# A new order of one head's work in the attention block: transposes of the probabilities beside their own scores

## The chip, the cores and the metric

The kernel runs on one core of a Trainium2 chip. The metric is the device time of one launch in microseconds (us). The kernel before takes 1200.87 us, the median of three runs (1200.04 to 1202.19). TensorE does the matrix products and transposes, VectorE and ScalarE the elementwise work, GpSimd (POOL in the profile) the rest of it, and SyncE's queue issues transfers.

## The reference

A decoder of two layers serves a prompt of 512 tokens and 8 single sample tokens. All is float32. The change lies in layer 0, attention over 8 heads of width 128, and there in the part of the prompt:

```python
h = rmsnorm(x, norm_g)
q, k, v, g = jnp.split(h @ w_in, 4, axis=-1)
q = rope(rmsnorm(q.reshape(B, T, A_HEADS, A_HEAD_DIM), q_g), pos)
k = rope(rmsnorm(k.reshape(B, T, A_HEADS, A_HEAD_DIM), k_g), pos)
o = moba_attention(q, k_all, v_all, q_pos0).reshape(B, T, A_WIDTH)   # for the prompt: causal softmax(q k^T / sqrt(128)) v
return x + (o * jax.nn.silu(g)) @ w_out, k, v
```

The samples attend to 256 cached tokens and themselves in a later block. Layer 1 is an mLSTM with a projection of width 6144. Neither is touched.

## The kernel before

The program is a row of blocks: constants, `build_attention` (about 2 to 302 us), the samples' attention with the output projection, then layer 1. A block has one instruction stream for each engine. The streams are written by hand and meet by semaphores. Each engine works through its stream in order, so the order in the text sets the order of the work.

`build_attention` runs over 8 heads. The 512 tokens are four tiles t of 128. Head h uses buffer half j = h mod 2. For one head:

- `load_w` (SP) brings the head's columns of `w_in` in eight transfers. `cast_w` (ScalarE, L329) rounds them, a quarter at a time (i = 0 to 3), into `w_hi`. `split_w` (GpSimd, L450) subtracts to get the rest, `w_lo`, quarter by quarter, and waits for the cast and for the samples' products of the same quarter.
- `project(h, j, t)` (TensorE, L625) computes tile t of q, k, v and the gate g by 24 matmuls: 8 slices of the inner width, by hi x hi, lo x hi and hi x lo. For t = 0 it waits, pair of slices by pair of slices, for the split. `take_proj` (ScalarE, L339) copies the result into `raw`.
- `samples(h, j, turn)` (TensorE, L613) does the projection of the 8 samples, `take_smp` (ScalarE) and `smp_sum` (VectorE, L495 to L497) gather it. GpSimd's split and TensorE's samples of the next head wait for parts of these.
- `norm_rope` (VectorE, L525 to L543) normalises and rotates q and k of all tiles into `qk`, and makes the gate `sg` with `tanh` (ScalarE, L351). GpSimd's `rstd_qk` (L455) does a power in between.
- `turn_group(h, j, g)` (TensorE) transposes through two alternating PSUM banks `tr`: g = 0, 1, 2 are q, k and the gate (L637), g = 3 to 6 the probabilities of tiles 0 to 3 (L642), with 1, 2, 3 and 4 transposes. `take_tr` (ScalarE, L359 to L366) copies each out; group g waits until group g-2 has been copied.
- `scores(h, t)` (TensorE, L649) has two alternating banks, too. `softmax` (VectorE, L550 to L552) masks and finds the maximum, `exp` (ScalarE, L372) exponentiates, `norm_probs` (VectorE, L557, L558) scales.
- `values` (TensorE, L657) multiplies the transposed probabilities by v. `gate_o` (VectorE, L564) multiplies by the gate.

`step(h, j)` of TensorE, ScalarE and GpSimd and `head(h, j, turn)` of VectorE hold the order for one head. The heads overlap: while head h is in its transposes and scores, TensorE projects head h+1, and ScalarE and GpSimd cast and split the weights of head h+2. In the kernel before, TensorE's step is: projection tile 0 of h+1, probability transposes of h-1, projection tile 1, values of h-1, samples of h+2, q, k and gate transposes of h, projection tile 2, scores 0 and 1, projection tile 3, scores 2 and 3. Head 7 has no head to project: its probabilities are transposed right behind its scores.

Of the kernel before, what the change touches and what calls it, by code (L numbers as in the profile page):

```python
# [21 lines left out]
NT = SEQ // P  # L22
TT = NT + 1
A_HEADS, A_DIM = 8, 128
# [174 lines left out]
def build_attention(nc, c, io):  # L199

    with ExitStack() as ctx:
# [53 lines left out]
        def nth(t):  # L255

            return (t + 1) % TT
# [49 lines left out]
        def _(act):  # L307
# [17 lines left out]
            def cast_w(h, j, i, turn):  # L325
                act.wait_ge(w_in[j][i], 32 * (turn + 1))
                if isinstance(h, int) and h == 1:
                    act.wait_ge(x_turned, 2 * nth(i) + 2)
                nc.scalar.copy(w_hi[:, j, 2 * i:2 * i + 2], w[:, j, 2 * i:2 * i + 2]).then_inc(w_cast, 1)  # L329
# [12 lines left out]
            def take_smp(h, j, turn):  # L342
                act.wait_ge(smp_proj, 4 * h + 4)
                need(act, smp_out[j], 64 * turn)
                nc.scalar.copy(raw[0:DEC, j, NT, :, :].rearrange("p m d -> p (m d)"), pjs[0:DEC, :]).then_inc(smp_taken, 1)

            def tanh(h, j):
                act.wait_ge(raw_ready, NT * (h + 1))
                act.wait_ge(smp_summed, h + 1)
                need(act, sg_ready, h)  # L350
                nc.scalar.activation(th[:], raw[:, j, :, 3, :], ACT.Tanh, scale=0.5).then_inc(tanh_ready, 1)  # L351

            def take_tr(h, j, g):

                act.wait_ge(tr_ready, 7 * h + g + 1)
                src = tr[:, (7 * j + g) % 2, :]
                if g < 2:
                    need(act, s_ready, NT * h)
                    nc.scalar.copy((qT, kT)[g][:], src).then_inc(tr_taken, 1)  # L359
                elif g == 2:  # L360
                    need(act, o_gated, h)
                    nc.scalar.copy(gT[:], src).then_inc(tr_taken, 1)
                else:
                    t = g - 3
                    need(act, o_ready, h)
                    nc.scalar.copy(probT[:, 0:t + 1, t * P:(t + 1) * P],  # L366
                                   src[:, 0:(t + 1) * P].rearrange("p (k q) -> p k q", q=P)).then_inc(tr_taken, 1)

            def exp(h, j, t):
                act.wait_ge(nmax_ready, NT * h + t + 1)  # L370
                need(act, tr_ready, 7 * (h - 1) + 4 + t)
                nc.scalar.activation(prob[:, t, 0:(t + 1) * P], sc[:, t % 2, 0:(t + 1) * P], ACT.Exp,  # L372
                                     bias=nmax[:, t:t + 1], scale=A_SCALE,
                                     accum_out=rsum[:, t:t + 1]).then_inc(p_exp, 1)

            def step(h, j, turn=0, with_next=True, with_cast=True, next_turn=1):

                n = (lambda t: take_proj(h + 1, 1 - j, t, turn)) if with_next else (lambda t: None)
                cast = (lambda i: cast_w(h + 2, j, i, next_turn)) if with_cast else (lambda i: None)
                if not (isinstance(h, int) and h == 0):  # L380
                    for g in range(3, 7):
                        take_tr(h - 1, 1 - j, g)
                tanh(h, j)
                cast(0)
                cast(1)
                n(0)
                n(1)
                for g in range(3):
                    take_tr(h, j, g)
                cast(2)  # L390
                n(2)
                exp(h, j, 0)
                exp(h, j, 1)
                if with_cast:
                    take_smp(h + 2, j, next_turn)
                cast(3)
                n(3)
                exp(h, j, 2)
                exp(h, j, 3)

            act.wait_ge(zeroed, 1)
            sums(NT)
# [14 lines left out]
            for t in (2, 3):  # L417
                take_proj(0, 0, t, 0)
                cast_w(1, 1, 2 * t - 4, 0)
                cast_w(1, 1, 2 * t - 3, 0)  # L420
            step(0, 0)
            with act.Fori(0, A_HEADS // 2 - 2) as i:
                step(2 * i + 1, 1, i + 1, next_turn=i + 1)
# [1 line left out]
            step(A_HEADS - 3, 1, A_HEADS // 2 - 1, next_turn=A_HEADS // 2 - 1)  # L425
            step(A_HEADS - 2, 0, A_HEADS // 2 - 1, with_cast=False)
            step(A_HEADS - 1, 1, with_next=False, with_cast=False)
            for g in range(3, 7):
                take_tr(A_HEADS - 1, 1, g)

        @block.gpsimd
        def _(pool):
# [39 lines left out]
        def _(dve):  # L472
# [18 lines left out]
            def smp_sum(h, j):  # L491

                dve.wait_ge(smp_taken, h + 1)
                smp = raw[0:DEC, j, NT, :, :].rearrange("p m d -> p (m d)")
                chain(nc.vector.tensor_tensor(smp, smp, pjs[QUADS[1], :], ALU.add))  # L495
                chain(nc.vector.tensor_tensor(smp, smp, pjs[QUADS[2], :], ALU.add))
                nc.vector.tensor_tensor(smp, smp, pjs[QUADS[3], :], ALU.add).then_inc(smp_summed, 1)  # L497
# [15 lines left out]
            for q in range(2):  # L513
                g = qk_gain[:, q:q + 1, :].broadcast_to([P, TT, A_DIM])
# [31 lines left out]
            def softmax(h, t):  # L546

                dve.wait_ge(s_ready, NT * h + t + 1)
                d = sc[:, t % 2, t * P:(t + 1) * P]
                chain(nc.vector.tensor_tensor(d, d, c.causal[:], ALU.add))  # L550
                chain(nc.vector.tensor_reduce(nmax[:, t:t + 1], sc[:, t % 2, 0:(t + 1) * P], AX_X, ALU.max, negate=True))
                nc.vector.tensor_scalar(nmax[:, t:t + 1], nmax[:, t:t + 1], A_SCALE, None,  # L552
                                        ALU.mult).then_inc(nmax_ready, 1)

            def norm_probs(h, t):
                dve.wait_ge(p_exp, NT * h + t + 1)
                chain(nc.vector.reciprocal(rinv[:, t:t + 1], rsum[:, t:t + 1]))  # L557
                nc.vector.tensor_scalar(prob[:, t, 0:(t + 1) * P], prob[:, t, 0:(t + 1) * P], rinv[:, t:t + 1], 0.5,  # L558
                                        ALU.mult, ALU.mult).then_inc(p_normed, 1)
# [7 lines left out]
            def head(h, j, turn, with_sum=True):  # L567
                norm_rope(h, j, turn)
                if not (isinstance(h, int) and h == 0):
                    gate_o(h - 1)  # L570
                for t in (0, 2):
                    softmax(h, t)
                    softmax(h, t + 1)
                    norm_probs(h, t)
                    norm_probs(h, t + 1)
                    if t == 0 and with_sum:
                        smp_sum(h + 2, j)

            head(0, 0, 0)
            head(1, 1, 0)  # L580
# [10 lines left out]
        def _(pe):  # L591
# [37 lines left out]
            def turn_group(h, j, g):  # L629
                need(pe, tr_taken, 7 * h + g - 1)  # L630
                bank = tr[:, (7 * j + g) % 2, :]
                if g < 3:
                    if g == 0:
                        pe.wait_ge(sg_ready, h + 1)
                    for t in range(NT):
                        src = sg[:, j, t, :] if g == 2 else qk[:, j, t, g, :]
                        last = nc.tensor.transpose(bank[:, t * P:(t + 1) * P], src, c.ident[:])  # L637
                else:
                    t = g - 3
                    pe.wait_ge(p_normed, NT * h + t + 1)  # L640
                    for k in range(t + 1):
                        last = nc.tensor.transpose(bank[:, k * P:(k + 1) * P], prob[:, t, k * P:(k + 1) * P], c.ident[:])  # L642
                last.then_inc(tr_ready, 1)
# [16 lines left out]

            def step(h, j, with_next=True, next_turn=None):
                n = (lambda t: project(h + 1, 1 - j, t)) if with_next else (lambda t: None)
                later = not (isinstance(h, int) and h == 0)
                n(0)
                if later:
                    for g in range(3, 7):
                        turn_group(h - 1, 1 - j, g)
                n(1)
                if later:
                    values(h - 1, 1 - j)  # L670
                if next_turn is not None:
                    samples(h + 2, j, next_turn)
                for g in range(3):
                    turn_group(h, j, g)
                n(2)
                scores(h, 0)
                scores(h, 1)
                n(3)
                scores(h, 2)
                scores(h, 3)  # L680

            turn_x(NT)
            pe.wait_ge(hs_done, 2)
# [15 lines left out]
            step(A_HEADS - 3, 1, next_turn=A_HEADS // 2 - 1)  # L699
            step(A_HEADS - 2, 0)  # L700
            step(A_HEADS - 1, 1, with_next=False)
            for g in range(3, 7):
                turn_group(A_HEADS - 1, 1, g)
            values(A_HEADS - 1, 1)


# [1628 lines left out]
```

## Time and profile before

| | |
|---|---|
| median of 3 runs | 1200.87 us |
| the profiled execution | 1202.19 us |
| its span, first to last instruction | 1200.5 us |
| TensorE matmuls busy | 1096.3 us, 91% of the span |
| VectorE, ScalarE, GpSimd busy | 584.8, 342.2, 172.7 us |
| mean granted TensorE clock | 0.956 |

Times in the profile are us from the first instruction. Busy times of TensorE's matmuls are modelled at their ends, as they are pipelined: neighbouring rows overlap. PEld is the load of weights, PE the matmul. A row can merge neighbouring instructions of one kind (x7 is seven of them). What stands in brackets at its end is the idle time of the engine before it, with what ended it.

### The profile page before, as it was taken

How to read it: one execution, taken by the hardware profiler on the slowest of the kernel's cores; microseconds unless marked ns; L12 is line 12 of the kernel's file. 1: busy time of each engine (PE TensorE's matmuls, PEld its weight loads, DVE VectorE, ACT ScalarE, POOL GpSimd, SP SyncE). 2: the span in 40 equal slices, each digit the busy share in tenths (PEclk: the TensorE clock that was granted, in tenths of full speed). 3: DMA queues.
4: the chain of work that ended last, by engine and by line, in shares of the span. 5: the costliest groups of instructions: out<-in, count | busy, mean ns of one | idle time of the engine just before them, and what ended most of it. 6: DMA issues, size and time to landing. Idle time of an engine off the chain costs nothing. (4 is left out here: it accounts for less than half of the span.)

```text
span 1200.5 us, 14731 instructions
## 1 busy us (share of the span) xinstructions
PE 1096.3 (91%) x4981; PEld 716.4 (60%) x4981; DVE 584.8 (49%) x996; ACT 342.2 (29%) x641; POOL 172.7 (14%) x148
## 2 busy tenths in 40 slices
PE   5899999996896499999599999999999999996998
PEld 3677777773343277777464477446844585443776
DVE  4655555556475345553334643454444444356332
ACT  4433443423000012111244214431342224423210
POOL 5433444411000000000210102010110101010000
PEclk9999999997798699999799999999999999997999
DMA  8232222322875544444238962597239931983211
GB/s 237 71 90 75 72 69 69 87 88 88 311 241 182 183 78 143 142 141 179 62 128 298 338 161 90 203 340 238 89 134 331 285 100 42 325 317 143 70 70 72
DMA packets 140524, 191.57 MB, mean 160 GB/s; under 512 B 28482, under 2 KB 81586, under 8 KB 138902
## 3 DMA queue, kind: packets, MB, share of 16 engines
q1 hardware_dynamic: 112790, 156.25, 40.0%
q0 software_dynamic: 5808, 24.35, 6.2%
q10 hardware_dynamic: 21872, 10.28, 3.1%
q8 instruction: 31, 0.51, 0.2%
q14 instruction: 23, 0.19, 0.1%
HBM read 135.73 MB, written 55.24 MB: 159 GB/s over the span
## 5 line engine op out<-in xcount | busy, mean ns | idle before, releaser
L1800 DVE SCALAR_TENSOR_TENSOR state<-state,s_all,outer 128x1024 f32<-128x1024 f32 x64 | 81.3, 1283 | 103.0 <-DMA state<-in_state_C 81.2
L1989 PE MATMUL tok_ps<-w_og,hT 128*128 128x512 f32 (+1 forms) x320 | 121.5, 598 | 0.0
L1312 PE MATMUL xm_ps<-hT,shared 128*128 128x260 f32 x512 | 117.8, 389 | 1.5 <-PEq L111 1.2
L1312 PEld LDWEIGHTS xm_ps<-hT,shared 128*128 128x128 f32 x512 | 97.2, 192 | 22.2 <-issue 5.5
L625 PE MATMUL pj<-w_hi_a,h_hi_a 128*128 128x512 f32 x256 | 106.2, 415 | 3.9 <-POOL w_lo_a L450 3.9
L1660 ACT ACTIVATE outer<-v_bcast,k_cols 128x512 f32<-128x512 f32 x128 | 81.8, 710 | 85.0 <-DMA v_bcast<-keep_v_rows 84.5
L625 PE MATMUL pj<-w_lo_a,h_hi_a 128*128 128x512 f32 x256 | 101.2, 395 | 0.0
L625 PE MATMUL pj<-w_hi_a,h_lo 128*128 128x512 f32 x256 | 100.8, 394 | 0.0
L450 POOL TENSOR_TENSOR w_lo_a<-w_in,w_hi_a 128x1024 fp32r<-128x1024 f32 x32 | 77.9, 2458 | 88.7 <-ACT w_hi_a L329 49.6
L1989 PEld LDWEIGHTS tok_ps<-w_og,hT 128*128 128x128 f32 (+1 forms) x320 | 48.7, 169 | 70.1 <-issue 62.9
L1923 PE MATMUL col_ps<-hT,shared 128*128 128x260 f32 x384 | 86.7, 384 | 0.0
L1923 PEld LDWEIGHTS col_ps<-hT,shared 128*128 128x128 f32 x384 | 72.0, 190 | 13.2 <-issue 2.6
L927 PE MATMUL out_ps<-w_in,oT 128*128 128x512 f32 (+1 forms) x160 | 65.7, 681 | 4.9 <-DVE x L854 2.6
L2019 PE MATMUL tok_ps<-v_m,shared 128*128 128x512 f32 x128 | 60.0, 612 | 0.5 <-DVE og L1824 0.4
L625 PEld LDWEIGHTS pj<-w_hi_a,h_hi_a 128*128 128x128 f32 x256 | 48.1, 188 | 17.2 <-POOL w_lo_a L450 4.7
L625 PEld LDWEIGHTS pj<-w_hi_a,h_lo 128*128 128x128 f32 x256 | 48.2, 188 | 11.9 <-issue 1.4
L625 PEld LDWEIGHTS pj<-w_lo_a,h_hi_a 128*128 128x128 f32 x256 | 48.0, 188 | 11.4
L2221 PE MATMUL y_ps<-w_hi,g_hi 128*128 128x512 f32 x128 | 51.0, 398 | 2.5 <-DVE g_lo L2178 2.1
L927 PEld LDWEIGHTS out_ps<-w_in,oT 128*128 128x128 f32 (+1 forms) x160 | 26.8, 186 | 42.4 <-issue 38.5
L2221 PE MATMUL y_ps<-w_lo,g_hi 128*128 128x512 f32 x128 | 50.5, 395 | 0.0
L2221 PE MATMUL y_ps<-w_hi,g_lo 128*128 128x512 f32 x128 | 50.5, 394 | 0.0
L339 ACT ACTIVATE raw<-pj,x_r 128x512 f32<-128x512 f32 x32 | 21.4, 686 | 96.0 <-PE pj L625 65.8
(273 smaller groups left out, 1614.4 us busy)
## 6 DMA issues: line engine op xcount, KB each, us to landing
state<-in_state_C SPq DMA_DIRECT2D x64, 512.0 KB, 5.2
out_C_sample<-state SPq DMA_DIRECT2D x64, 512.0 KB, 6.2
w_in<-in_a_w_in SPq DMA_DIRECT2D x64, 256.0 KB, 4.0
shared<-in_m_w_in SPq DMA_DIRECT2D x10, 1024.0 KB, 6.1
kv_cache<-in_cache_k SPq DMA_DIRECT2D x16, 512.0 KB, 4.8
kv_cache<-in_cache_v SPq DMA_DIRECT2D x16, 512.0 KB, 6.0
w_og<-in_m_w_in POOLq DMA_DIRECT2D x4, 2048.0 KB, 12.7
v_bcast<-keep_v_rows SPq DMA_DIRECT2D x32, 256.0 KB, 6.0
```

The lines of the kernel that those rows point to most:

```text
L339: nc.scalar.activation(raw[:, j, t, :, :].rearrange("p m d -> p (m d)"), pj[:, t % 2, :], ACT.Copy, scale=x_r[:, t:t + 1]).then_inc(raw_re ...
L450: nc.gpsimd.tensor_tensor(w_lo[:, j, k], w[:, j, k], w_hi[:, j, k].bitcast(F32), ALU.subtract).then_inc(w_split, 1)
L625: last = nc.tensor.matmul(pj[:, t % 2, :], a, b[:, j, k, :, :].rearrange("p m d -> p (m d)"), start=(k == 0 and n == 0), stop=(k == KT - 1 ...
L927: last = nc.tensor.matmul(out_ps[out, g % 2, :], c.oT[:, h, t * P:t * P + p], wo[:, h, n * 512:(n + 1) * 512], start=(h < sums), stop=(h > ...
L1312: last = nc.tensor.matmul(xm_ps[:, 2 * (f % 2) + s, 0:HALF], w[:, f // 2, k, (f % 2) * P:(f % 2 + 1) * P], c.hT[:, k, s * HALF:(s + 1) * H ...
L1660: last = nc.scalar.activation(outer[:, g, d, :], vb[:, b % 2, :], ACT.Copy, scale=kc[:, 2 * g + d, b:b + 1])
L1800: nc.vector.scalar_tensor_tensor(out=state[:, k % 4], in0=state[:, k % 4], scalar=s_all[:, 0, ds(h, 1), b], in1=outer[:, g], op0=ALU.mult, ...
L1923: last = nc.tensor.matmul(col_ps[:, u % 4, 0:HALF], wz[:, f % 2, k, :], c.hT[:, k, s * HALF:(s + 1) * HALF], start=(k == 0), stop=(k == KT ...
L1989: last = nc.tensor.matmul(tok_ps[out, u % 2, :], c.hT[:, k, t * P:t * P + p], wg[:, k, :], start=(k < sums), stop=(k >= KT - sums))
L2019: last = nc.tensor.matmul(tok_ps[:, u % 2, :], kd[:, s, d * P:(d + 1) * P], v[:, s, :], start=(s == 0), stop=(s == NT - 1))
L2221: last = nc.tensor.matmul(ps[:, bank(n, t), :], a, b, start=(first_f and f == 0 and k == 0), stop=(last_f and f == HALF_F - 1 and k == 2))
```

## The change

TensorE transposes the probabilities of head h at the end of its own step, behind scores 2 and 3, instead of in the next step between two projections. Values of h-1 and the samples of h+2 follow projection tile 0 directly, and projection tile 1 follows them. ScalarE's stream is reordered to match: `take_tr` of groups 3 to 6 comes in the same step behind all four exponentials; the casts are spread over the end of the step (0 behind exponential 1, 1 behind exponential 3, 2 between transposes 4 and 5, 3 behind 6); `take_smp` follows the last cast, and `tanh` of head h+1 ends the step. VectorE does softmax of tile t and then scales tile t-1, and does `smp_sum` behind all four tiles instead of behind the first two. No instruction is added or removed.

```diff
@@ scalar, step(h, j)
-                if not (isinstance(h, int) and h == 0):
-                    for g in range(3, 7):
-                        take_tr(h - 1, 1 - j, g)
-                tanh(h, j)
-                cast(0)
-                cast(1)
                 n(0)
                 n(1)
                 for g in range(3):
                     take_tr(h, j, g)
-                cast(2)
                 n(2)
                 exp(h, j, 0)
                 exp(h, j, 1)
-                if with_cast:
-                    take_smp(h + 2, j, next_turn)
-                cast(3)
+                cast(0)
                 n(3)
                 exp(h, j, 2)
                 exp(h, j, 3)
+                cast(1)
+                take_tr(h, j, 3)
+                take_tr(h, j, 4)
+                cast(2)
+                take_tr(h, j, 5)
+                take_tr(h, j, 6)
+                cast(3)
+                if with_cast:
+                    take_smp(h + 2, j, next_turn)
+                if with_next:
+                    tanh(h + 1, 1 - j)
@@ scalar, ahead of the first step
+            tanh(0, 0)
             step(0, 0)
@@ vector, head(h, j, turn)
-                for t in (0, 2):
+                for t in range(NT):
                     softmax(h, t)
-                    softmax(h, t + 1)
-                    norm_probs(h, t)
-                    norm_probs(h, t + 1)
-                    if t == 0 and with_sum:
-                        smp_sum(h + 2, j)
+                    if t:
+                        norm_probs(h, t - 1)
+                norm_probs(h, NT - 1)
+                if with_sum:
+                    smp_sum(h + 2, j)
@@ tensor, step(h, j)
-                later = not (isinstance(h, int) and h == 0)
                 n(0)
-                if later:
-                    for g in range(3, 7):
-                        turn_group(h - 1, 1 - j, g)
-                n(1)
-                if later:
+                if not (isinstance(h, int) and h == 0):
                     values(h - 1, 1 - j)
                 if next_turn is not None:
                     samples(h + 2, j, next_turn)
+                n(1)
                 for g in range(3):
                     turn_group(h, j, g)
                 n(2)
...
                 n(3)
                 scores(h, 2)
                 scores(h, 3)
+                for g in range(3, 7):
+                    turn_group(h, j, g)
```

The loops over groups 3 to 6 of the last head, which stood behind the last step on ScalarE and TensorE, go, as the step now holds them.

## Rows read from the trace of the kernel before

**Rows 1.** Stretch: length; busy PE, PEld, DVE, ACT, POOL; granted clock; DMA share, GB/s

```profile
112.30:144.20 31.90, 31.45 (x151) 23.42 (x150) 18.13 (x33) 13.28 (x25) 12.55 (x6) 1.00 0.30 84
```

**Rows 2.** Timeline, TensorE: start us, us, engine, line, operation; one head

```profile
80.29 1.66 PE L649 MATMUL sc<-kT,qT 128*128 128x384 f32 x4
81.39 0.79 PE L625 MATMUL pj<-w_hi_a,h_hi_a 128*128 128x512 f32 x1
...
87.35 0.49 PE L642 MATMUL norm_ps_a<-ident,shared 128*128 128x128 f32 x3
88.05 0.98 PE L642 MATMUL norm_ps_a<-ident,shared 128*128 128x128 f32 x7 [0.21 <-ACT shared L366]
88.79 0.47 PE L625 MATMUL pj<-w_hi_a,h_hi_a 128*128 128x512 f32 x1
...
94.48 2.32 PE L657 MATMUL o_ps<-shared,raw 128*128 128x512 f32 x8
...
98.57 1.09 PE L637 MATMUL norm_ps_a<-ident,qk 128*128 128x128 f32 x8
...
112.33 1.66 PE L649 MATMUL sc<-kT,qT 128*128 128x384 f32 x4
```

**Rows 3.** Timeline, all engines, behind the scores of head 6

```profile
270.59 1.66 PE L649 MATMUL sc<-kT,qT 128*128 128x384 f32 x4
...
273.67 0.69 ACT L372 ACTIVATE shared<-sc,nmax 128x512 f32<-128x512 f32 x1 [0.45 <-DVE nmax L552]
...
274.26 0.19 ACT L372 ACTIVATION_READ_ACCUMULATOR shared<-sc,nmax 128x1 f32 x1
274.35 0.53 ACT L366 COPY shared<-norm_ps_a 128x128 f32<-128x128 f32 x2
...
274.66 1.74 PE L642 MATMUL norm_ps_a<-ident,shared 128*128 128x128 f32 x7 [2.07 <-ACT shared L366]
```

**Rows 4.** Stretches of time, PE alone: us, busy, PEclk, DMA share, GB/s

```profile
275.00:275.50 0.50, 0.41 (x3) 0.56 1.01 418
...
281.50:282.00 0.50, 0.21 (x1) 0.61 0.00 0
...
285.00:285.50 0.50, 0.28 (x2) 0.80 0.62 172
...
288.50:289.00 0.50, 0.50 (x3) 0.79 0.00 0
```

**Rows 5.** Timelines of ScalarE, VectorE and GpSimd, 140 to 182 us

```profile
141.08 1.04 ACT L329 CAST w_hi_a<-w_in 128x1024 fp32r<-128x1024 f32 x1
...
140.75 0.16 DVE L557 RECIPROCAL rinv<-rsum 128x1 f32<-128x1 f32 x1 [0.24 <-ACT shared L372]
...
141.33 0.68 DVE L495 TENSOR_TENSOR raw<-raw,pj_s 8x512 f32<-8x512 f32 x1
...
142.76 0.69 DVE L497 TENSOR_TENSOR raw<-raw,pj_s 8x512 f32<-8x512 f32 x1
...
148.73 1.49 DVE L525 TENSOR_TENSOR rot<-raw 128x1280 f32<-128x1280 f32 x1
...
158.10 0.82 DVE L543 SCALAR_TENSOR_TENSOR sg<-th,raw 128x640 f32<-128x640 f32 x1
...
161.84 7.09 POOL L450 TENSOR_TENSOR w_lo_a<-w_in,w_hi_a 128x1024 fp32r<-128x1024 f32 x3 [6.69 <-PE pj_s L613]
```

**Rows 6.** Timeline, VectorE and TensorE beside a split, first projection of head 1

```profile
55.27 2.97 DVE L531 TENSOR_TENSOR rot<-raw,sin_g 128x640 f32<-128x640 f32 x1
...
57.62 0.51 PE L625 MATMUL pj<-w_hi_a,h_hi_a 128*128 128x512 f32 x1 [1.99 <-POOL w_lo_a L450]
...
58.17 0.82 DVE L532 TENSOR_TENSOR rot<-raw,sin_g 128x640 f32<-128x640 f32 x1
```

**Rows 7.** Timeline, TensorE at the gate's transposes, one head

```profile
99.97 0.66 PE L637 MATMUL norm_ps_a<-ident,sg 128*128 128x128 f32 x4 [0.32 <-ACT qT L359]
...
100.39 0.48 PE L625 MATMUL pj<-w_hi_a,h_hi_a 128*128 128x512 f32 x1
```

More of the change, by code:

```diff
@@ L427, in _ @@
             step(A_HEADS - 1, 1, with_next=False, with_cast=False)
-            for g in range(3, 7):
-                take_tr(A_HEADS - 1, 1, g)
         @block.gpsimd
@@ L662, in step @@
                 n = (lambda t: project(h + 1, 1 - j, t)) if with_next else (lambda t: None)
-                later = not (isinstance(h, int) and h == 0)
                 n(0)
-                if later:
-                    for g in range(3, 7):
-                        turn_group(h - 1, 1 - j, g)
-                n(1)
-                if later:
+                if not (isinstance(h, int) and h == 0):
                     values(h - 1, 1 - j)
@@ L701, in _ @@
             step(A_HEADS - 1, 1, with_next=False)
-            for g in range(3, 7):
-                turn_group(A_HEADS - 1, 1, g)
             values(A_HEADS - 1, 1)
```

## Prediction, made before the changed kernel ran

> **What bounds the kernel now.** I read four views. First the stretches of time, cut at the scores of each head: in [rows 1] the reader is to see that in one head of the attention block TensorE works 31.45 of 31.90 us at a granted clock of 1.00, while ScalarE (13.28), VectorE (18.13) and GpSimd (12.55) are less than 60% busy. TensorE's own order of work sets the pace of a head. Then the timeline of TensorE over one head [rows 2]: from the third score matmul at 80.29 to the same one of the next head at 112.33 it is 32.04 us. The first projection begins at 81.39 and the transposes of the probabilities at 87.35. They are over when the second projection begins, at 88.79, so the block costs 1.44 us, 0.21 of it a wait. The second projection lasts to 94.48 (5.69 us), values and samples to 98.57 (4.09), and q, k, gate transposes, third projection, scores and fourth projection to 112.33 (13.76). The probabilities need softmax, exponential and scaling first, which the other engines do while TensorE is in the first projection. Then the timeline of the end of the block [rows 3], where the kernel before already has what the change makes the rule: head 6's transposes follow its scores with no projection between. Last, the clock there, and the copies and splits of weights [rows 4 to 6], and, for the order within TensorE's queue, [rows 7].
>
> I count from S, the start of the third score matmul of a head; "+4.07" is 4.07 us after it.
>
> **TensorE's moved transposes.** Their number does not change, only their place: right behind the scores on which they depend. TensorE's queue is in order, so everything behind them waits too: the next head's first projection, and with it values, samples and all that follows. The bare price is in [rows 3]: S is 270.59, the second exponential ends at about 274.45, ScalarE then copies transposes 3 and 4 out (274.35 is the start of the merged copies), and the last seven transposes start at 274.66, +4.07, after 2.07 us of idleness. The two banks of the transposes are what makes them wait for ScalarE: transpose 5 needs the copy of 3, transpose 6 that of 4.
>
> **VectorE's new order.** Scaling of block 1 is now put between the softmax parts of blocks 2 and 3. It takes 140.75 to 141.33, 0.58 us [rows 5], and so block 3's exponential moves from +3.08 to +3.66, its end from about +3.86 to +4.45. Block 3's own scaling follows it, and its end near +5.2 is not the last wait, as the next part shows.
>
> **ScalarE's new order.** Behind the last exponential stands now a cast of weights, cast(1), ahead of the copies that TensorE waits for. One cast is 1.04 us [rows 5]: +4.45 to +5.5. The copies of transposes 3 and 4 take two times 0.27 [rows 3]: TensorE's transpose 5 starts at about +5.8. In [rows 2] the next projection starts 0.74 us after the start of the last seven transposes (88.05 to 88.79). So the projection would start at +6.55 where it now starts at +1.10.
>
> **The splits on GpSimd.** The first projection of head h+2 waits for the split of its weights, pair by pair, and a split waits for its cast. Today all casts are done ahead of S. In the new order only cast(0) is. Cast(1) ends at +5.5, cast(2) at about +7.0, cast(3), behind the copies of transposes 5 and 6, at about +9.1. Three splits take 7.09 us [rows 5] and are serial: they end at +7.9, +10.3 and +12.7. A quarter of the projection is 5.69 / 4 = 1.42 us, so the first two quarters run to +9.4, the third waits to +10.3 and ends at +11.7, the fourth waits to +12.7 and ends at +14.15. Such waits of a projection for a split stand in the trace once more, 1.99 us [rows 6].
>
> **The sum for a head.** Values and samples, and the second projection (5.69), stand behind: +14.15 + 5.69 = +19.84 where they now begin their 4.09 us at 94.48 - 80.29 = +14.19. That is 5.65 us more for a head, if the clock stays at 1.00. VectorE's sums of the samples are moved to behind all scaling and need the copy that ScalarE makes after cast(3), +9.1 to +9.7. They take 141.33 to 143.45, 2.1 us, so norm_rope of the next head starts at +11.8 and ends, with the gate, 158.92 - 148.73 = 10.2 us later [rows 5], at +22.0. It is first needed when the second projection has ended, 19.84 + 4.09 = +23.9. So it is hidden with 1.9 us to spare. Without that cover each us beyond would be a us of the head. ScalarE's tanh, moved ahead of the next head, is one operation on an engine that has nothing to do until the next projection ends, and costs nothing.
>
> **The clock.** In [rows 4] a slice whose mean is 0.56 holds the fall from 1.00 (2.4 GHz) to 0.50 (1.2 GHz), near 275.06 or +4.5, behind the 2.07 us idle with few transposes around it [rows 3]. The slice with mean 0.61 holds the return, near 281.89, 6.8 us later. The next spell lasts from 285.3 to 288.7, 3.4 us, and its fall, too, came after a wait. Matmuls take twice as long at the lower level. If the clock falls at +4.5 and is back 3.4 us later, at +7.9, the waits for the splits take up all that is lost. If it takes 6.8, to +11.3, the transposes end 0.7 later, the first quarter of the projection ends at +10.1, the second at +12.1, the third at +13.5, the fourth at +14.95: 0.8 us more. I take half of it, 0.4, so 6.05 us for a head. The Trainium skill, "TensorE: Matmul & The Clock Gate", section "HAM oscillation — how this bites in real kernels", says that a loop whose every turn holds a wait pays a return of the clock in every turn, and counts half of the throttled time as lost. By its rule the 6.8 us spell would cost 3.4 us a head on top of the 5.65. The trace agrees that a wait brings the fall; no row shows whether the loss would come on top of the waits for the splits. From the rows alone, half of a spell of 6.8 us lost in full gives 9.05 a head: a rival below.
>
> **How many heads.** The new wait is at the end of heads 0 to 5, six times, all with casts. Heads 6 and 7 have it already, and differ by VectorE's order alone: 0.6 us once, at the end of head 6, since norm_rope of head 7 waits behind. At head 7 the same exchange brings forward the softmax of block 2 and the two cancel. In head 0 samples(2) runs ahead of a projection whose length has hidden its load. No row has the load's end. If it were late, it would cost at most 5.7 us once, the length of the projection that no longer lies ahead; if it is in, nothing, which I take, as the load is issued when head 0's last projection ends, a whole projection earlier. The range holds the other end. Nothing is taken away in return but the wait of 0.21 us per head, which is in the 1.44. The later stages keep their work, and I count them at nothing.
>
> **The sum.** 6 x 6.05 + 0.6 = 36.9 us. The profiled execution took 1202.19 us (span 1200.5, the rest lies around it), so 1239.1 against that; the median of the three runs is 1200.87, 1.3 lower, which gives 1237.8. I say 1238. No change that can be told is within 0.2%, 2.4 us.
>
> **The rivals.** (A) ScalarE's casts and GpSimd's splits hide, and only the bare wait of [rows 3] is new. The transposes go on at +4.07 + 0.6, the projection runs +5.4 to +11.1, and a head costs 11.1 + 5.69 - 14.19 = 2.6 more: 6 x 2.6 + 0.6 = 16, so 1217. Against it: cast(1) stands ahead of the copies in program order on an engine without reordering. Chance 0.09.
> (B) The clock's loss comes on top in full, 9.05 a head: 54.9 in all, 1256. For it: the clock falls in both spells [rows 4]. Against it: it falls early enough to lie beside waits that are there anyway. If it falls late, at +8, the loss is nearer to this. Chance 0.17.
> (C) norm_rope becomes the last wait. The third split overlaps VectorE's first operations of it, and in [rows 6] such an overlap turns one operation from 0.82 into 2.97 us. Then the gate is ready at +24.2 instead of +22.0, against +23.9: 0.3 us a head, 2 in all, 1240. It moves nothing. From 3 us of delay on it would cost 1.1 a head. It shares the forecast's range. The Trainium skill, "SBUF — State Buffer", section "SBUF: two separate sides", says that the later of the two engines blocks for the whole instruction; the row of 2.97 us agrees.
> (D) Not slower. The mechanism: TensorE lets the matmuls of the next projection run past the waiting transposes. They are free of them, apart from the order. Then the wait is filled with 5.69 us of projection, and the price of a head is 0 to 0.5 us; 1201 to 1204. It decides if one ready matmul passes one waiting transpose. Against it [rows 7]: at 99.97 the gate's transposes start after a wait of 0.32 us, though the third projection was ready behind them, and its first matmul starts at 100.39, after them. Chance 0.03. That it gets faster would need a wait somewhere that the new order removes; there is 0.45 us a head of idleness in all [rows 1], so 2.7 us at most. Chance 0.02.
>
> **How the numbers follow.** The forecast with (C) has the rest, 0.69. Its own range is 5.0 to 7.3 us a head, 1231 to 1246. For 8 in 10 the range reaches toward (A) and (B): 1227 to 1255. Faster 0.02, the same 0.03, slower 0.95.
>
> **What would show it.** In the profile after: the transposes of the probabilities wait 3 us or more for ScalarE's copy in each of the first six heads; the projection waits for GpSimd's w_lo twice a head, about 1 us each; the distance between the third score matmuls of neighbouring heads is near 38 us; the granted clock dips behind each head's scores; sg comes before the q transposes want it. I am wrong if casts or splits fall outside that chain (A), if the dips of the clock lengthen projections beyond the splits (B), if the q transposes wait for sg, or if the time between heads stays at 32 us.

## The result: 33 us slower, and the profile after

The changed kernel takes 1233.59 us (median of 4 runs, 1230.57 to 1235.72), the one before 1200.45 us (4 runs). The ratio is 1.0277, interval 1.0256 to 1.0299. The forecast was 1238, range 1227 to 1255.

The profiled execution took 1236.23 us, its span is 1234.5 us. First the busy times of the page. No instruction was added. TensorE's busy time grew by 12.2 us (in a head it is 33.5 us at a mean clock of 0.95 and 32.48 at 1.00, against 31.45 before), its idle time by 21.8 us (from 104.2 to 126.0).

```profile
PE 1108.5 (90%) x4981; PEld 722.2 (59%) x4981; DVE 592.3 (48%) x996; ACT 339.9 (28%) x641; POOL 172.5 (14%) x148
```

The stretches from one head's third score matmul to the next, for heads 0 to 5 (length; PE busy; granted clock; DMA share, GB/s). A head took 31.85 to 32.04 us before; it takes 37.5 now. The last row is a head without samples; it took 30.62 us before (239.97 to 270.59). Where the mean clock is 0.95, the head holds one stretch at the lower level, called a dip from here on.

```profile
84.08:121.58 37.50, 33.56 (x152) 0.95 0.26 71
121.58:159.03 37.45, 33.46 (x152) 0.95 0.27 71
159.03:196.54 37.51, 33.74 (x152) 0.95 0.27 71
196.54:234.04 37.50, 33.48 (x151) 0.95 0.27 70
234.04:271.54 37.50, 32.48 (x152) 1.00 0.26 71
271.54:307.51 35.97, 30.54 (x136) 1.00 0.20 74
```

From 84.08 to 307.51 it is 223.43 us, against 270.59 - 80.29 = 190.30 before: 33.1 us more over six heads, 5.52 a head. All else in the profiled pair evens out: the first of these scores comes 3.8 us later (the clock dipped between 30 and 40 us, mean 0.85, and again in head 1's first projection; experiments 6 and 7, with the same code there, have that score at 80.35 and 80.43, so it is the execution's and not the change's), the end of the block, from head 6's score to the output projection, takes 0.8 less (339.52 - 307.51 against 303.41 - 270.59), and the later stages 2.1 less (the rest to the 34.0 us between the spans).

The timeline of one head's new wait, as [rows 2] and [rows 3] show it for before; S is 121.58. All engines:

```profile
119.11 2.40 POOL L451 TENSOR_TENSOR w_lo_a<-w_in,w_hi_a 128x1024 fp32r<-128x1024 f32 x1 [16.34 <-ACT w_hi_a L329]
...
121.58 1.66 PE L650 MATMUL sc<-kT,qT 128*128 128x384 f32 x4
...
123.08 0.27 PE L643 MATMUL norm_ps_a<-ident,shared 128*128 128x128 f32 x1
...
124.10 0.41 PE L643 MATMUL norm_ps_a<-ident,shared 128*128 128x128 f32 x2 [0.75 <-DVE shared L559]
...
125.19 0.69 ACT L372 ACTIVATE shared<-sc,nmax 128x512 f32<-128x512 f32 x1 [0.91 <-DVE nmax L553]
...
125.87 1.03 ACT L329 CAST w_hi_a<-w_in 128x1024 fp32r<-128x1024 f32 x1
...
126.80 0.54 ACT L366 COPY shared<-norm_ps_a 128x128 f32<-128x128 f32 x2
126.98 7.06 POOL L451 TENSOR_TENSOR w_lo_a<-w_in,w_hi_a 128x1024 fp32r<-128x1024 f32 x3 [5.48 <-ACT w_hi_a L329]
...
127.20 0.98 PE L643 MATMUL norm_ps_a<-ident,shared 128*128 128x128 f32 x7 [2.68 <-ACT shared L366]
...
129.02 1.09 ACT L329 CAST w_hi_a<-w_in 128x1024 fp32r<-128x1024 f32 x1
129.97 0.57 ACT L345 COPY raw<-pj_s 8x512 f32<-8x512 f32 x1
...
132.62 2.77 DVE L526 TENSOR_TENSOR rot<-raw 128x1280 f32<-128x1280 f32 x1
```

And TensorE alone behind it:

```profile
127.94 0.47 PE L626 MATMUL pj<-w_hi_a,h_hi_a 128*128 128x512 f32 x1
...
134.09 0.50 PE L626 MATMUL pj<-w_hi_a,h_hi_a 128*128 128x512 f32 x1 [0.17 <-POOL w_lo_a L451]
...
135.59 2.32 PE L658 MATMUL o_ps<-shared,raw 128*128 128x512 f32 x8
...
145.35 1.03 PE L638 MATMUL norm_ps_a<-ident,qk 128*128 128x128 f32 x8
```

These rows show the chain: the last exponential (125.19), the cast (125.87), the copies (126.80), the transposes (127.20). Beside it run the three splits that end at 134.04, and the last quarter of the projection starts at 134.09. Values begin at +14.01. Before, they began at +14.19 with the second projection already done; now its 5.69 us still lie behind them, which makes 5.51 us more.

### The profile page after: what moved, and what is told of

Same layout as the page of the kernel before. It is cut to its first block and busy times, and to the rows that moved or that the text cites. A ratio compares the mean times of both kernels' runs of the same rounds, so it can differ in the third digit from the quotient of the medians.

```text
span 1234.5 us, 14723 instructions
## 1 busy us (share of the span) xinstructions
PE 1108.5 (90%) x4981; PEld 722.2 (59%) x4981; DVE 592.3 (48%) x996; ACT 339.9 (28%) x641; POOL 172.5 (14%) x148
## 5 line engine op out<-in xcount | busy, mean ns | idle before, releaser
L626 PE MATMUL pj<-w_hi_a,h_hi_a 128*128 128x512 f32 x256 | 109.5, 428 | 7.2 <-POOL w_lo_a L451 7.1
L626 PE MATMUL pj<-w_lo_a,h_hi_a 128*128 128x512 f32 x256 | 104.4, 408 | 0.0
L626 PE MATMUL pj<-w_hi_a,h_lo 128*128 128x512 f32 x256 | 103.9, 406 | 0.0
L626 PEld LDWEIGHTS pj<-w_lo_a,h_hi_a 128*128 128x128 f32 x256 | 50.1, 196 | 12.2
L551 DVE TENSOR_TENSOR sc<-sc,causal 128x128 f32<-128x128 f32 x32 | 9.5, 297 | 98.1 <-PE sc L650 98.0
```

Of the source, the lines that this page charges most:

```text
L626: last = nc.tensor.matmul(pj[:, t % 2, :], a, b[:, j, k, :, :].rearrange("p m d -> p (m d)"), start=(k == 0 and n == 0), stop=(k == KT - 1 ...
```

## The experiments

Each is timed against the kernel before, on one chip. The chip is not the same for all of them: the kernel before has a median of 1200.97 us beside experiments 1, 2, 7 and 9, 1201.23 beside 3, 10 and 11, 1199.65 beside 4, 5, 6 and 12, and 1201.51 beside 8. A difference of two medians from different groups is uncertain by that much, and the ratios are the better guide there. "Changed kernel" is the one of the diff above, 1233.59 us. In the edits, lines of `step` are meant.

**1. The casts where they were.**

```diff
 scalar, step, on the changed kernel
+                cast(0)
+                cast(1)
                 n(0)
                 n(1)
                 for g in range(3):
                     take_tr(h, j, g)
+                cast(2)
                 n(2)
                 exp(h, j, 0)
                 exp(h, j, 1)
-                cast(0)
+                cast(3)
...
-                cast(1)
...
-                cast(2)
...
-                cast(3)
```

> The changed kernel, but ScalarE's four casts stand where the kernel before has them, so all splits are done ahead of the exposed softmax. My theory (casts and GpSimd's serial splits are about half of the 5.55 us a head): the projection behind the probabilities' transposes starts near S+5.4 and waits for no split, a head costs 2.6 us more than before instead of 5.55, and the whole is near 1200.5 + 16 = 1217 (ratio 1.013), plus up to 1.6 us a head where the clock dips, since the waits for the splits that covered a dip are gone: up to 1226. So heads with a dip should be about 1.6 us longer than heads without. Rival (TensorE's wait for ScalarE's copies alone sets the loss): the splits never mattered, only cast(1) ahead of the copies did, 1.0 us a head, and the whole stays near 1227 without any dip.

Measured: 1232.72 us, ratio 1.0262 (1.0236 to 1.0287). A miss of both: 16 us above my number, and hardly better than the changed kernel. The timeline of VectorE and GpSimd says why. In the kernel before the splits wait for the samples of h+2, which TensorE does behind the second projection, when norm_rope is over. In the changed order the samples come ahead of that projection. With the casts ready, too, GpSimd goes straight on from norm_rope's power to the splits, and they fall on the last two operations of norm_rope:

```profile
97.22 1.49 DVE L533 TENSOR_TENSOR rot<-rot 128x1280 f32<-128x1280 f32 x1
...
97.50 7.04 POOL L449 TENSOR_TENSOR w_lo_a<-w_in,w_hi_a 128x1024 fp32r<-128x1024 f32 x2
...
98.74 3.57 DVE L538 TENSOR_TENSOR qk<-rot,qk_ss 128x1280 f32<-128x1280 f32 x1
102.34 2.87 DVE L542 SCALAR_TENSOR_TENSOR sg<-th,raw 128x640 f32<-128x640 f32 x1
```

The two operations of VectorE took 1.49 and 0.82 us before [rows 5]. They took 4.1 us more here, the gate came late, and TensorE waited for it:

```profile
105.36 1.43 PE L636 MATMUL norm_ps_a<-ident,qk 128*128 128x128 f32 x8 [2.12 <-DVE sg L542]
```

The times also show who held whom. The first split starts at 97.50, while an operation of VectorE runs until 98.71, and takes 3.46 us instead of 2.4. VectorE's next operation, started at 98.74, ends at 102.31, 1.35 us behind that split. The second split takes 3.61 us, to 104.5, and the gate's operation ends at 105.21, 0.7 us behind it. The ends come in turn, one engine's instruction after the other's.

TensorE waited 8.8 us for the gate in five heads. That explains part of the loss, not all: these heads took 36.9 to 38.4 us, and the clock dipped in four of them. A dip did not cost 1.6 us each time, as I had expected: one head with a dip took 36.92 us, the one without 36.97. Experiments 4 and 5 take the collision and the dips away one after the other.

**2. Cast(1) behind the copies that TensorE waits for.**

```diff
-                cast(1)
                 take_tr(h, j, 3)
                 take_tr(h, j, 4)
+                cast(1)
                 cast(2)
```

> The changed kernel, but ScalarE's cast(1) stands behind the copies of transposes 3 and 4 instead of ahead of them. TensorE's transposes 5 and 6 come 1 us earlier, the three splits 0.5 us later. My theory (the chain of three splits ends last): a head is 0.5 us longer than in the changed kernel, 1234 to 1238. Rival (TensorE's wait for the copies is what counts): a head is 0.9 us shorter, 1228.

Measured: 1239.31 us, 1.0319 (1.0295 to 1.0343). TensorE's transposes came earlier and the whole got 5.7 us slower where I had 3, and 1.3 us above the theory's range. The chain of splits ends last, not the wait for the copies. Four of the first five heads took 37.8 to 38.0 us, 0.3 to 0.5 more than in the changed kernel, as forecast. The first took 39.74:

```profile
87.84 8.88 POOL L451 TENSOR_TENSOR w_lo_a<-w_in,w_hi_a 128x1024 fp32r<-128x1024 f32 x3 [5.93 <-ACT w_hi_a L329]
...
93.04 1.47 DVE L526 TENSOR_TENSOR rot<-raw 128x1280 f32<-128x1280 f32 x1
...
96.77 0.50 PE L626 MATMUL pj<-w_hi_a,h_hi_a 128*128 128x512 f32 x1 [2.49 <-POOL w_lo_a L451]
```

Here norm_rope's first operation was not lengthened (1.47 us). The third split, started at 92.5, took 4.20 us instead of 2.4 and ended 2.2 us behind that operation, and TensorE waited for it. The meeting of the two engines can delay either.

**3. One split taken out of that chain.** Cast(1) stands directly behind cast(0), ahead of `n(3)`.

```diff
                 cast(0)
+                cast(1)
                 n(3)
                 exp(h, j, 2)
                 exp(h, j, 3)
-                cast(1)
                 take_tr(h, j, 3)
```

> The changed kernel, but ScalarE's cast(1) directly behind cast(0), ahead of the last projection's copy. Two splits, not three, are left behind the exponentials. My theory (serial splits): cast(2) ends near S+5.9, the splits end at +8.3 and +10.6, the projection's last quarter starts there and ends at +12.0: 3.5 us a head more than before, 1221 to 1224 in all. Rival (the casts' own place on ScalarE counts, not the splits): only the 1.0 us of cast(1) ahead of the copies is saved, 4.5 us a head, 1227.

Measured: 1224.80 us, 1.0197 (1.0170 to 1.0223), 0.8 above the theory's range. Its heads at clock 1.00 are near the length worked out (35.51 and 35.66 against 31.9 + 3.5 = 35.4), those with a dip took 36.24 to 36.54 us:

```profile
80.36:115.87 35.51, 32.10 (x152) 1.00 0.27 75
115.87:152.13 36.26, 33.35 (x152) 0.95 0.27 74
```

**4. All casts behind the q, k and gate copies.** Here the splits meet neither norm_rope nor the end of the head.

```diff
                 for g in range(3):
                     take_tr(h, j, g)
+                for i in range(4):
+                    cast(i)
                 n(2)
...
-                cast(0)
...
-                cast(1)
...
-                cast(2)
...
-                cast(3)
```

> The changed kernel, but all four casts stand behind the copies of q, k and gate, ahead of the copy of projection 2. The splits then lie behind norm_rope (no collision on VectorE) and are done ahead of the exposed softmax. My theory (three causes: the bare exposure 2.6 us a head, the splits' chain up to 3 us more, and where the splits come early instead, their collision with norm_rope): a head costs 2.6 us more than before where the clock stays up, 34.55 us from score to score, and 0.7 to 1.6 more where it dips; in all 1217 to 1223. Rival (the collision is not what cost the second early-cast kernel its gain, the values and the samples behind them are): 1230 again.

The "second early-cast kernel" of that text is experiment 1.

Measured: 1223.80 us (1216.46 to 1227.43), 1.0189 (1.0162 to 1.0216), 0.8 above the theory's range and far from the rival's 1230. The first head took 34.64 us, where 34.55 had been worked out for a head that bears only the wait for softmax, exponentials and copies, with no split in it. The second has a dip that nothing covers:

```profile
81.86:116.50 34.64, 31.82 (x151) 1.00 0.28 77
116.50:152.72 36.22, 33.35 (x151) 0.95 0.27 74
```

**5. The same with the clock held up.** Seven matmuls whose results nobody reads fill TensorE's wait.

```diff
 tensor, step, on the kernel of experiment 4
                 for g in range(3, 7):
                     turn_group(h, j, g)
+                    if g == 4:
+                        for _ in range(7):
+                            nc.tensor.matmul(ops[:], h_hi[:, 0, 0:P], h_lo[:, 0, :], start=True, stop=True)
```

> The kernel with the casts ahead of projection 2, with 7 such extra matmuls between probability transposes 4 and 5. There no wait for a split covers a dip. My theory: every head now takes 34.5 to 34.7 us, and the whole is 4 to 8 us below the same kernel without them, 1213 to 1217. Rival (the clock does not matter): no difference.

Measured: 1213.10 us, 1.0102 (1.0079 to 1.0124), 10.7 us below experiment 4, with more work in it. The time is in the range, the gain is above the 4 to 8 us expected. The dipped head is back:

```profile
82.07:116.70 34.63, 33.39 (x158) 1.00 0.27 77
116.70:151.35 34.65, 33.40 (x158) 1.00 0.27 77
```

So an uncovered dip costs 36.22 - 34.65 = 1.6 us. In the one profile of experiment 4 it was two dips over six heads, 3.2 us. The medians differ by more, and the two profiles say in part where it lies. Heads 6 and 7 have the fill too, and from head 6's score to the output projection it is 30.89 us instead of 32.00. The first 32 matmuls of the output projection take 13.97 us instead of 15.67, as the clock is up when they begin. That makes 6.0 us of the 8.8 by which the spans differ. The rest lies in later stages, and whether it belongs to the fill isn't shown.

**6. The changed kernel with the same fill, 11 matmuls.**

> The changed kernel with 11 extra matmuls of 0.23 us, whose results nobody reads, between probability transposes 4 and 5, where TensorE waits 2.6 us for ScalarE. They keep it busy and leave the rest of the order. My theory (the dips of the clock in the changed kernel lie under the waits for the splits): the granted clock is 1.00 in the heads, a head stays at 37.5 us, and the time moves by less than 3 us, 1230 to 1234. Rival (the dips cost half of their length in each head): 1.7 us a head less, 1223.

Measured: 1231.68 us, 1.0260 (1.0240 to 1.0280), 1.9 below the changed kernel, with overlapping intervals. The first five heads took 37.40 to 37.48 us at clock 1.00; in the changed kernel they took 37.45 to 37.51 at 0.95, and 37.50 at 1.00. The dips in the changed kernel cost nothing in its heads. TensorE waits for the splits instead, 8.2 us in twelve waits of at most 0.7.

**7. VectorE's old softmax order in the changed kernel.**

```diff
-                for t in range(NT):
+                for t in (0, 2):
                     softmax(h, t)
-                    if t:
-                        norm_probs(h, t - 1)
-                norm_probs(h, NT - 1)
+                    softmax(h, t + 1)
+                    norm_probs(h, t)
+                    norm_probs(h, t + 1)
```

> The changed kernel, but VectorE does the softmax parts of two tiles and then scales both, as before; the sums of the samples stay last. My theory: the last exponential and all behind it come 0.58 us earlier in heads 0 to 5, a head is 0.58 us shorter, 1229 to 1231 in all. Rival (VectorE's order hides under other waits): no change, 1233.6.

Measured: 1234.62 us (1230.28 to 1234.97), 1.0271 (1.0246 to 1.0296): no gain. The heads differ by the clock, though:

```profile
80.43:117.37 36.94, 32.18 (x151) 1.00 0.25 72
117.37:155.08 37.71, 34.16 (x152) 0.91 0.26 71
```

Without a dip a head is 0.56 us shorter, as expected. TensorE's wait is now in one piece of 3.0 to 3.2 us, where the changed kernel has two, 0.75 and 2.5 to 2.7. In two of the six heads the mean clock was 0.91, and they were 0.2 longer than in the changed kernel. Two others were at 0.95 and two at 1.00. In the profiled execution, the fastest of the five, the six heads together still took 1.4 us less (222.00 against 223.43). The next experiment holds the clock up.

**8. The same with 11 matmuls of fill.**

> The changed kernel with VectorE's old softmax order and the 11 extra matmuls between probability transposes 4 and 5. It asks whether the gain that VectorE's old order did not bring alone was lost to longer dips of the clock. My theory: with the clock held up each of heads 0 to 5 takes 36.9 to 37.0 us, 0.5 less than the changed kernel's 37.5, and the whole is 3 us below the filled changed kernel, 1228 to 1229. Rival (VectorE's order is hidden): 37.5 us a head and 1231.7 as in the filled changed kernel.

Measured: 1227.41 us, 1.0215 (1.0190 to 1.0241), 4.3 below experiment 6 and 0.6 below the theory's range. Every head is 0.4 to 0.5 us shorter than in experiment 6:

```profile
80.41:117.35 36.94, 34.71 (x162) 1.00 0.26 73
117.35:154.37 37.02, 34.61 (x163) 1.00 0.27 72
```

**9. VectorE's new order alone, on the kernel before.** The edit is VectorE's part of the diff above.

> The kernel before with VectorE's new order alone (softmax of a tile, then scaling of the one ahead of it; sums of the samples behind all tiles). norm_rope starts 2.7 us later and ends near 161.6 where the q transposes begin at 162.5 in the kernel before. My theory: hidden, 0.6 us at the end of the block at most, 1200 to 1202. Rival: the order of VectorE is itself a part of the loss in each head, 2 us or more: above 1212.

Measured: 1202.12 us, 1.0003 (0.9985 to 1.0022). Its first five heads are 31.80 to 32.04 us long. The order is hidden there.

**10. Values and samples ahead of the second projection, on the kernel before.**

```diff
-                n(1)
                 if later:
                     values(h - 1, 1 - j)
                 if next_turn is not None:
                     samples(h + 2, j, next_turn)
+                n(1)
```

> The kernel before, but TensorE does values of h-1 and samples of h+2 ahead of the second projection, as the changed kernel does, with the probabilities' transposes left between the first projection and values. My theory: values now wait for ScalarE's copy of the last transpose with nothing in between, 0.9 us a head, 1204 to 1206. Rival (this part of the order is free): 1200.5.

Measured: 1208.07 us (1202.02 to 1211.14), 1.0056 (1.0034 to 1.0077), 2.1 above the range. Each of the first five heads is 0.9 to 1.1 us longer, of which 0.68 is the wait for ScalarE's copy; in the profiled execution another 1.8 us lie ahead of the first head, where the clock dipped in head 1's first projection (mean 0.73 from 50 to 60 us):

```profile
82.08:115.04 32.96, 31.69 (x151) 1.00 0.28 81
```

In the changed kernel this wait doesn't exist, as the copies are long done. The 1.0 us is what one would pay for the order of values without moving the transposes.

**11 and 12. The kernel before with its own waits shortened.** The mechanism of the new splits' wait stands once in the kernel before, in head 1 [rows 6], and dips of the clock stand at its end [rows 4].

```diff
 scalar, ahead of the first step, on the kernel before
             for t in (2, 3):
-                take_proj(0, 0, t, 0)
                 cast_w(1, 1, 2 * t - 4, 0)
                 cast_w(1, 1, 2 * t - 3, 0)
+                take_proj(0, 0, t, 0)
```

`cast_w` of head 1 waits for the last `sums`, too, as it overwrites x.

> The kernel before with one edit elsewhere: head 1's casts stand one tile earlier in ScalarE's stream, ahead of the copies of projections 2 and 3 of head 0. It is aimed at the two waits of the first projection of head 1 for its splits (1.87 and 1.99 us), the same mechanism that the change makes the rule. My theory: both waits go, 1196 to 1197.5. Rival (the splits then collide with VectorE's work, or another wait takes the place): no change, 1200.5.

Measured: 1196.32 us, 0.9958 (0.9936 to 0.9979). Both waits are gone; the first score is at 75.93 instead of 80.29.

The last kernel adds to it a helper, in the last step and behind it: 9 matmuls between transposes 4 and 5 of heads 6 and 7, 3 ahead of their values, 24 behind the values of head 6, and 8 behind those of head 7.

```diff
+            def fill(n):
+                pe.wait_ge(raw_ready, NT * A_HEADS)
+                for _ in range(n):
+                    nc.tensor.matmul(pj[:, 0, :], h_hi[:, 0, 0:P], h_lo[:, 0, :], start=True, stop=True)
```

> The kernel before with head 1's casts one tile earlier and with such extra matmuls in the waits of the block's last 30 us (heads 6 and 7, and behind the last values), where the kernel before runs at the lower clock. The order is untouched. My theory: the last transposes, values and the first output projections run at the upper clock: 1196.3 - 4 to 6 = 1190 to 1193. Rival (these stretches are set by VectorE and ScalarE, and the output projection by its own start): 1196 as without them.

Measured: 1191.86 us, 0.9931 (0.9915 to 0.9947), 7.8 us under the kernel before beside it. Against the one without fill it is 4.5 us by the medians, 3 us by the ratios, whose intervals overlap a little. In the profiles, head 6's score to the output projection takes 30.38 us instead of 33.13 in experiment 11. In stretches of TensorE alone, first the kernel before, then this one, from the wait behind head 6's scores on:

```profile
270.60:290.00 19.40, 12.20 (x40) 0.74 0.39 136
290.00:303.40 13.40, 8.39 (x22) 0.71 0.00 1
303.40:309.40 6.00, 5.99 (x8) 0.52 0.68 171
```

```profile
266.00:286.00 20.00, 17.93 (x79) 1.00 0.38 132
286.00:300.00 14.00, 12.52 (x48) 1.00 0.13 25
300.00:306.00 6.00, 6.00 (x15) 1.00 0.97 379
```

Before, 8 matmuls of the output projection began in its first 6 us at the lower clock; at the upper one 15 begin in a stretch of 6 us.

## Why the prediction came out as it did

**The moved transposes and the order of TensorE's queue**: right in place and size. The next projection started at 127.94, +6.36, forecast +6.55. The wait came otherwise than the sign said: not 3 us or more for ScalarE's copy, but 0.75 for VectorE's scaling and then 2.5 to 2.7 for the copy, in each of the six heads. Rival (D) is out: the first split had ended at 121.51, so the projection's first matmuls were ready, and they did not run ahead of the waiting transposes. The samples of head 2, which now come ahead of a projection, started without a wait (61.95), so the load that could have cost up to 5.7 us was in.

**VectorE's order**: 0.58 us a head forecast. The heads without a dip in experiment 7 show 0.5 to 0.56, experiment 8 against 6 shows 0.4 to 0.5 in all. Taken back alone it brings no gain in the median. The undivided wait and the longer spells at the lower clock in two heads fit that, but the one profile does not account for the whole. The 0.6 us forecast once at the end of head 6 can't be told: from its score to the output projection it is 32.82 us in the kernel before, 32.01 in the changed one and 33.58 in experiment 9, each with another mean clock (0.72, 0.79, 0.75).

**ScalarE's cast and the splits' chain**: right in place and size. Cast at 125.87 (+4.3, forecast +4.45), splits end at +12.46 (forecast +12.7), values at +14.01 (forecast +14.15). Experiment 3 takes one split out of the chain and a head at clock 1.00 gets 2.0 us shorter; experiment 4 takes out all and it gets 2.85 us shorter. So of a head's 5.5 us, 2.7 is the wait for softmax, exponentials and copies alone, and 2.85 the casts and splits. Rival (A), which has those hidden, is out. What I had not seen is that the casts can't simply go back to where they stood (experiment 1).

**The two waits for w_lo, 1 us each**: there, but smaller. Where the clock stays up they are twice 0.68 us, in the changed kernel in heads 4 and 5 and in experiment 6 in all six. Head 4:

```profile
244.16 0.50 PE L626 MATMUL pj<-w_hi_a,h_hi_a 128*128 128x512 f32 x1 [0.68 <-POOL w_lo_a L451]
...
246.49 0.50 PE L626 MATMUL pj<-w_hi_a,h_hi_a 128*128 128x512 f32 x1 [0.67 <-POOL w_lo_a L451]
```

Where the clock dips there is one of 0.17 to 0.28 us at most, since slow matmuls use the time.

**norm_rope**: hidden, as forecast, but with less to spare. The third split met its first operation, 2.77 instead of 1.49 us, so rival (C)'s mechanism ran in each head; the gate was ready at 144.21, +22.6, and wanted at 145.35. In experiment 1 the same collision made TensorE wait up to 2.2 us in a head. The prediction knew it as a delay of VectorE; experiment 2 shows that it can delay the split instead. The Trainium skill, "SBUF — State Buffer", section "SBUF: two separate sides", has the shared ports as a lock held for a whole instruction. The turns of experiment 1 agree: each instruction ends a little less than its usual length behind the other engine's.

**The clock**: this is the term that was mis-sized. I put 0.4 us a head, 2.4 in all; it measured 0.0 to 0.1 in the heads. Nor did it dip behind each head's scores, as the signs had it: in the profile it did in heads 0 to 3 and not in 4 and 5. I also placed the fall too early, at +4.5. In the changed kernel it came later, near 90.97 in head 0 (+6.9), and lay on the projection itself:

```profile
90.50:91.00 0.50, 0.50 (x4) 0.97 1.14 302
91.00:94.00 3.00, 3.00 (x8) 0.50 0.83 217
94.00:94.50 0.50, 0.50 (x3) 0.62 0.00 0
```

That is 3.4 us at the lower level, to 94.38. Eight matmuls started 0.43 us apart in it instead of 0.23, which is 1.6 us of work late, and the projection's last quarter still had to wait 0.28 us for its split. So the loss fits under the waits for the splits. In head 4, without a dip, the projection's last quarter starts 6.24 us after its first matmul (240.25 to 246.49), though the 18 matmuls between need only 4.2 at 0.23 us each. In head 0 they need 5.8, and the last quarter starts after 6.26 (90.28 to 96.54). A dip longer by more than 0.9 us would have cost something, by this working. A spell of 6.8 us, with which I had reckoned by half, did not come in these heads. Rival (B), the loss on top in full, is out for this kernel. It is what experiment 4 pays: 1.6 us for a dip of 3.4 us. The Trainium skill, "TensorE: Matmul & The Clock Gate", section "HAM oscillation — how this bites in real kernels", counts half of the throttled time as lost. Experiment 4 agrees (36.22 against 34.65, a dip from 122.42 to 125.84), the changed kernel does not (37.50 with a dip and without).

**The sum**: 5.65 + 0.4 a head forecast, 5.52 measured; 36.9 us in all against 33.1 by the medians, of which 2.4 is the clock's term and 0.6 the end of the block. The rest is in the working of the single steps.

Open is how often the clock dips from one execution to the next, and so how much of the 1.9 to 10.7 us that the fill gains by the medians lies in which stage, as each kernel has one profile. Also untried is the changed order of TensorE with the transposes parted, some ahead of and some behind the first projection.

## What to carry to other kernels

Work that depends on a chain through two other engines belongs behind something independent on its own in-order queue: here the 5.7 us projection between scores and transposes hid a chain whose last exponential ends about 4 us behind the score, and putting them side by side cost 2.7 us a head at once. Whatever is moved to the end of such a chain on the other engines (here casts, and the splits that follow them) lengthens it for the next consumer, and cost as much again. Moving it to the front again is not free either, if it then meets another engine's work (experiment 1). Before counting a dip of the clock, look for the wait that ends last behind it: here dips of 3.4 us were free under waits for GpSimd and cost 1.6 us where there were none.

## What the runs showed of the hardware

A wait of TensorE in two pieces (0.75 and 2.5 to 2.7 us, with two transposes between) gave a mean clock of 0.95 in four heads and 1.00 in two; one piece of 3.0 to 3.2 us gave 0.91 in two heads, 0.95 in two and 1.00 in two. Each is one execution. Matmuls whose results nobody reads, put into the waits, held the clock at 1.00 in heads 0 to 5 of three kernels, and made four kernels 1.9 (within its uncertainty), 4.5, 7.2 and 10.7 us faster by the medians than the same ones without. At the lower level, 0.50, matmuls of 512 columns started 0.43 us apart, at the upper 0.23. VectorE and GpSimd, each with two operands in SBUF, held each other up: VectorE's operations took 2.77, 2.87 and 3.57 us instead of 1.49, 0.82 and 1.49, and GpSimd's splits 3.46 and 3.61 instead of 2.4.
